# A hybrid decoder layer on eight cores: the two tiles of memory tokens are transposed by DMA instead of by TensorE

## The chip, the cores and the metric

The kernel runs on one Trainium2 chip, on 8 cores at once. Every core does the same program on its own share of the query rows, and no core waits for another. The time of a run is the device time of the slowest core in microseconds (us). The engines of a core are TensorE (PE, with its weight loads PEld), VectorE (DVE), ScalarE (ACT), GpSimd (POOL) and SyncE (SP); PE multiplies, DVE and ACT move results out of PSUM and compute on them, and SP, POOL and ACT issue DMA transfers.

## The reference

One trunk layer and a final norm are computed for x of 8192 x 2048 and 256 memory tokens of the same width:

```
proj = rmsnorm(x, norm_g) @ w_in                 # split in conv, FoX and memory parts
u    = causal_depthwise_conv(cv_a * sigmoid(cv_b), 31 taps); layernorm, silu, @ w_conv_pw, * silu(gate)
fox  = causal attention, 8 heads of 128, logits biased by a running sum of log-sigmoid; * silu(gate)
mk, mv = split(rmsnorm(mem, mem_norm_g) @ w_mem_kv)
ymem = softmax(mq @ mk.T * scale) @ mv, 4 heads of 128, 256 memory tokens;   * silu(gate)
out  = rmsnorm(x + concat(conv, fox, ymem) @ w_out, final_g)
```

What the change touches is in the line of mk and mv: `rmsnorm(mem, mem_norm_g)`, 256 x 2048, must stand with its 2048 channels on the partitions before it can be multiplied by `w_mem_kv`.

## The kernel before, in words

The program has two parts. The first (lines 321 to 989, the functions named `p2_...`) works on a core's own 1024 rows, on 256 halo rows and on the 256 memory rows: norm, transposes, all projections of the own rows, the convolution, the memory attention. The second (`p4_...`) goes over all 8192 rows in 16 chunks, makes K and V of each and sweeps the FoX attention; after it comes the output projection. The order of the work in the first part is written out by hand in the list `oslots` (lines 434 to 528), and each engine walks the same list and takes its own share of each slot.

**Tiles.** The rows come as 12 tiles of 128 rows: 0 to 7 own, 8 and 9 halo, 10 and 11 memory (`NTL` is 12). For tile t, SP loads `xb` (line 593), ACT squares and sums it (L765, L767), and DVE writes the normed tile `hb[t % 4]` in bf16, 128 x 2048 (L895, slot `N`, semaphore `s_h`). In slot `T`, PE transposes the tile in two halves of 8 transposes of 128 x 128 (L663) into PSUM banks (`pT` for even tiles, `pSm` for odd ones), and ACT (L773, even tiles) or DVE (L911, odd tiles) copies each half to its place: `hTo` for own rows, `hTh` for the halo, `hmT` for the memory. Slots T 10 and T 11 stand between the last convolution projection (L752) and the first group of gate projections `fg` (L743).

**Projections.** Slot `A` is one accumulation of 16 matmuls over the channels into one of four PSUM banks `pmo`; accumulation n can start once accumulation n - 4 has been copied out (L706). Kinds: `b` and `a` (convolution inputs), `fg`, `mg` (gates), `mq`, `mk`, `mv` (memory query, key, value), `q`, `g`. Behind T 11 come 8 accumulations `fg`, 4 `mq`, 2 `mk` (the first that read `hmT`, L745), 4 `mq`, 2 `mk`, 2 `mv` (L747), and so on. ACT copies out `fg` (L846), `mq` (L837), `mk` (L839) and `mv` (L842).

**The folds.** Between these copies ACT also scales 16 pieces of the V weights for the second part: slot `FV` k multiplies a loaded piece `xp[k % 3]` by the norm gain (L790). Three stand ahead of T 10. Then one stands behind each of the copies of the `fg` accumulations 1, 4 and 7, and one behind each copy of the eight `mq` accumulations that follow. I call them fold 0 to fold 15. The pieces come over a ring of three buffers, load k of SP (L579, `ring_load`): load k waits for fold k - 3.

**The weights** of the projections come over POOL's DMA queue (L612), 2 x 512 KB for each group, into six buffers; each load waits until the old group in its buffer is used up.

**The convolution.** Slot `CV` a to b: 31 taps for each of 4 channel tiles, 124 instructions of about 1.3 us on DVE (L884), which write `acc`, 128 x 4 x 1024 in f32. Slot CV 16 to 110 stands right behind T 11. `acc` lies on the bytes of `hb`: `acc`'s channel tiles 2 and 3 on `hb[2]` and `hb[3]`, which hold the two memory tiles. The last taps, 110 to 124, stand between slots `MP` (memory attention, L688 on PE, L920 and L924 on DVE), and the sums for the layer norm (slot `LA`, L939, then `lm`, L725) come after MP 8.

Of the kernel before, what the change touches and what calls it, by code (L numbers as in the profile page):

```python
# [219 lines left out]
def build_nc():  # L220
# [30 lines left out]
    out = nc.dram_tensor("out", [NJ * 128, D], F32, kind="ExternalOutput").ap()  # L251
# [5 lines left out]
    with es:  # L257
        def sem(name):
            return es.enter_context(nc.semaphore(name))
# [62 lines left out]
        with p2:  # L322
# [6 lines left out]
            hb = [at(f"hb_{i}", [128, D], BF16, A_X1 + 4096 * i) for i in range(4)]  # L329
# [4 lines left out]
            hTh = at("hTh_1", [128, 16, 256], BF16, A_V)  # L334
# [33 lines left out]
            def on_scalar(t, half):  # L368
                return t % 2 == 0 or (t, half) == (3, 1)
# [3 lines left out]
            d_convw, d_wpw, d_grep, d_mg, d_ident = sem("d_convw"), sem("d_wpw"), sem("d_grep"), sem("d_mg"), sem("d_ident")  # L373
            d_wb = [[sem(f"d_wb{i}{h}") for h in range(2)] for i in range(6)]
            d_gsp = [sem("d_gsp0"), sem("d_gsp1"), sem("d_gsp2")]
            GB = (0, 1, 0, 2)
# [8 lines left out]

            NTL = 12

            def tile_src(t):
# [6 lines left out]
            def tile_dst(t, half):  # L395
                k = slice(half * 8, half * 8 + 8)
                if t < 8:
                    return hTo[:, k, t * 128:(t + 1) * 128]
                if t < 10:
                    return hTh[:, k, (t - 8) * 128:(t - 7) * 128]  # L400
                return hmT[:, k, (t - 10) * 128:(t - 9) * 128]

            def tr_evac(t, half):

                act = on_scalar(t, half)
                n = sum(on_scalar(*v) == act for v in itertools.product(range(NTL), range(2)) if v <= (t, half))
                return (s_trA if act else s_trV), n
# [7 lines left out]
            oslots = []  # L415
# [49 lines left out]
            for t in range(2):  # L465
                for qc in range(3):
# [3 lines left out]
                    if t == 1:  # L470
                        oslots.append(("FV", fv))
                        fv += 1
            oslots += [("T", 10), ("T", 11), ("CV", 16, 110)]
            for wi in range(4, 16):
# [70 lines left out]
            def nacc(kind):  # L545

                return max(n for n, a in enumerate(accs) if a[0] == kind) + 1
# [28 lines left out]
            def ring_load(e, it, src):  # L576
                if it >= 3:
                    e.wait_ge(*item_done(it - 3))
                e.dma_start(out=xp[it % 3][:], in_=src).then_inc(d_xp[it % 3], 16)  # L579
# [4 lines left out]
            def p2_sync(e):  # L584
# [17 lines left out]
                e.dma_start(out=negm[:], in_=negm_d).then_inc(d_const, 16)  # L602
                for k in range(16):
                    ring_load(e, k, w_in[k * 128:(k + 1) * 128, C_V:C_V + 1024])
                for q in range(8):
# [36 lines left out]
            def p2_tensor(e):  # L642
# [7 lines left out]
                for slot in oslots:  # L650
# [14 lines left out]
                    elif slot[0] == "MS":  # L665
                        a = slot[1]
                        qc, hh = a // 4, a % 4
                        if a == 0:
                            e.wait_ge(*nev("mv"))
                            e.wait_ge(*tr_evac(11, 1))  # L670
                        for mt in range(2):
# [4 lines left out]
                    elif slot[0] == "MP":  # L676
# [4 lines left out]
                        if r >= 2:  # L681
                            e.wait_ge(s_ym, 2 * (r - 2) + 2)
                        else:
                            e.wait_ge(*tr_evac(10, 1))
                        for i in range(2):
# [5 lines left out]
                    elif slot[0] == "A":  # L691
# [23 lines left out]
                        if kind == "mk":  # L715
                            e.wait_ge(*tr_evac(10, 1))
                            e.wait_ge(*tr_evac(11, 1))
                        if kind == "ymt":
# [142 lines left out]
            def p2_vector(e):  # L861
# [25 lines left out]
                for slot in oslots:  # L887
# [39 lines left out]
                    elif slot[0] == "CV":  # L927
                        e.wait_ge(d_convw, 32)
                        e.wait_ge(*ev_of[max(m for m, a in enumerate(accs) if a[:2] == ("a", 1))])
                        if slot[2] >= 110:  # L930
                            e.wait_ge(*ev_of[nacc("a") - 1])
                        conv(slot[1], slot[2])
                    elif slot[0] == "LA":
# [681 lines left out]
```

## Time and profile before

| | us |
|---|---|
| median of 3 runs | 1626.31 |
| lowest and highest of the runs | 1626.18 and 1779.76 |
| the profiled execution | 1626.6 |
| its span, first to last instruction, slowest core (core 7) | 1625.0 |
| spans of the eight cores | 1614.2 to 1625.0 |
| PE busy | 1595.7 (98% of the span) |
| ACT busy | 916.9 (56%) |
| DVE busy | 755.2 (46%) |

The span begins with about 40 us in which loads and norms go ahead of the first projections. From there on PE hardly pauses. The busy shares of ACT and DVE are means over stages that differ: in the first part, between 100 and 240 us, DVE is busy for more than nine tenths of the time with the convolution, while the DMA engines are busy nearly all the time as well. All times of a view count from the start of the span of the core that it shows; where no core is named it is core 7, the slowest.

### The profile page before, as it was taken

To read this page: it belongs to the slowest core of one execution; us is meant where nothing else is said; L and a number is where in the kernel's file an instruction comes from. 1 tells how busy PE (TensorE), PEld (TensorE's weight loads), DVE (VectorE), ACT (ScalarE), POOL (GpSimd) and SP (SyncE) were. 2 spreads that over 40 slices of the span, in tenths; PEclk is the share of its full clock that TensorE was granted. 3 is DMA by queue.
4 is the path that set the end of the run, shared out by engine and by line. 5 is a ranking of instruction groups with operands and counts; after the bars stand their busy time and mean duration, and the time that the engine had idled before them with its cause. 6 is when DMAs were issued, how large, how long until landed. Compare 5 with 4: busy or idle time off the path is not lost.

```text
span 1625.0 us, 33118 instructions; the slowest of 8 cores (1614.2 to 1625.0 us)
## 1 busy us (share of the span) xinstructions
PE 1595.7 (98%) x10952; PEld 966.0 (59%) x10952; DVE 755.2 (46%) x1748; ACT 916.9 (56%) x1809; POOL 132.3 (8%) x270
## 2 busy tenths in 40 slices
PE   7999999999999999999999999999999999999998
PEld 4465884455656565656565656566565655655444
DVE  5389997622433443334333433443343344342344
ACT  6544343633868777777686868665564643422432
POOL 1011100030000000000000000000001025611000
PEclk9999999999999999999999999999999999999999
DMA  9989975675506060506060615235162451559442
GB/s 247 222 173 208 204 165 91 143 198 136 143 12 151 15 149 15 143 15 150 15 144 14 163 25 134 48 116 113 45 150 43 128 103 62 118 92 204 179 144 90
DMA packets 52295, 191.21 MB, mean 118 GB/s; under 512 B 8356, under 2 KB 13092, under 8 KB 44836
## 3 DMA queue, kind: packets, MB, share of 16 engines
q0 software_dynamic: 13792, 65.54, 25.0%
q1 hardware_dynamic: 33750, 119.09, 22.9%
q10 hardware_dynamic: 4592, 4.46, 0.8%
q8 instruction: 98, 1.61, 0.4%
q14 instruction: 63, 0.52, 0.1%
HBM read 242.02 MB, written 12.58 MB: 157 GB/s over the span
## 4 chain that ended last, share of the span: by engine, by line
PE 92%; DMA 4%; ACT 1%; issue 1%; DVE 1%; SPq 0%; POOL 0%; ACTq 0%; DVEq 0%; POOLq 0%
PE pm L1203 27%; PE pm L1189 26%; PE pmm L749 9%; PE pO L1256 8%; PE pS L1234 7%; PE pm L1283 6%; PE pmm L743 5%; DMA wb<-w_pack 2%; DMA xp<-x_all 1%; DMA xb<-x_own 1%; PE pmm L752 1%; DMA xp<-w_in 1%; PE pmm L747 0%; PE pmm L745 0%; PE pmm L734 0%
## 5 line engine op out<-in xcount | busy, mean ns | idle before, releaser
L1189 PE MATMUL pm<-wv,xT 128*128 128x384 bf16 (+1 forms) x3072 | 514.5, 309 | 0.0
L1203 PE MATMUL pm<-xT,wk 128*128 128x512 bf16 x2048 | 504.7, 379 | 0.0
L1189 PEld LDWEIGHTS pm<-wv,xT 128*128 128x128 bf16 x3072 | 285.4, 98 | 117.0
L1362 ACT ACTIVATE P<-pS,bnd,rstd 128x384 bf16<-128x384 f32 (+3 forms) x376 | 224.0, 602 | 198.2 <-PE pS L1234 114.5
L1356 ACT ACTIVATE P<-pS,bdg,rstd 128x128 bf16<-128x128 f32 x392 | 179.2, 457 | 185.6 <-PE pS L1234 168.0
L1203 PEld LDWEIGHTS pm<-xT,wk 128*128 128x128 bf16 x2048 | 184.5, 98 | 149.2
L1256 PEld LDWEIGHTS pO<-V,P 128*128 128x128 bf16 x2192 | 178.2, 98 | 115.2 <-issue 6.8
L1256 PE MATMUL pO<-V,P 128*128 128x129 bf16 x2192 | 241.2, 221 | 1.1 <-DVE P L1468 0.7
L1359 ACT ACTIVATE P<-pS,bnd,rstd 128x384 bf16<-128x384 f32 (+2 forms) x392 | 239.4, 611 | 0.0
L1234 PE MATMUL pS<-qT,KT 128*128 128x384 bf16 (+3 forms) x712 | 235.0, 330 | 1.8 <-ACT P L1359 1.2
L1393 DVE CAST KT<-pm 128x512 bf16<-128x512 f32 x128 | 88.4, 691 | 236.6 <-PE pm L1203 236.5
L1387 DVE TENSOR_SCALAR V<-pm,rstd 128x384 bf16<-128x384 f32 (+1 forms) x192 | 109.7, 572 | 183.9 <-PE pm L1189 183.8
L749 PE MATMUL pmm<-hTo,wb 128*128 128x512 bf16 x768 | 173.4, 382 | 3.2 <-DMA wb<-w_pack 2.5
L884 DVE SCALAR_TENSOR_TENSOR acc<-uext,convw,acc 128x1024 f32<-128x1024 f32 x120 | 154.0, 1284 | 11.8 <-DVE acc L884 0.5
L303 ACT ACTIVATE xp<-xp 128x1024 f32<-128x1024 f32 x128 | 134.6, 1052 | 18.8 <-DMA xp<-x_all 18.7
L1468 DVE TENSOR_TENSOR P<-P,dmask 128x128 bf16<-128x128 bf16 x384 | 82.6, 221 | 131.7 <-ACT P L1356 130.5
L749 PEld LDWEIGHTS pmm<-hTo,wb 128*128 128x128 bf16 x768 | 74.7, 98 | 91.3 <-issue 8.3
L1234 PEld LDWEIGHTS pS<-qT,KT 128*128 128x128 bf16 x712 | 70.7, 99 | 63.4 <-issue 7.3
L1457 DVE SCALAR_TENSOR_TENSOR O<-O,fac,pO 128x387 f32<-128x387 f32 (+2 forms) x176 | 94.6, 538 | 0.3
L1145 POOL DMA_DIRECT2D xT<-x_t x30 | 16.0, 536 | 940.7 <-PE pm L1203 940.7
L743 PE MATMUL pmm<-wb,hTo 128*128 128x256 bf16 x768 | 84.3, 273 | 1.1 <-ACT mkT L839 1.1
L743 PEld LDWEIGHTS pmm<-wb,hTo 128*128 128x128 bf16 x768 | 75.0, 98 | 10.2 <-issue 1.5
(193 smaller groups left out, 1051.9 us busy)
## 6 DMA issues: line engine op xcount, KB each, us to landing
xp<-x_all SPq DMA_DIRECT2D x128, 512.0 KB, 4.6
xT<-x_t POOLq DMA_DIRECT2D x32, 1024.0 KB, 11.6
wb<-w_pack POOLq DMA_DIRECT2D x44, 512.0 KB, 15.2
xp<-w_in SPq DMA_DIRECT2D x32, 512.0 KB, 8.2
xb<-x_own SPq DMA_DIRECT2D x8, 1024.0 KB, 12.6
xo<-x_own SPq DMA_DIRECT2D x8, 1024.0 KB, 6.2
out<-obuf SPq DMA_DIRECT2D x14, 512.0 KB, 2.7
wv<-w_out POOLq DMA_DIRECT2D x8, 512.0 KB, 20.4
```

The lines of the kernel that those rows point to most:

```text
L303: e.activation(out=xp[it % 3][:], in_=xp[it % 3][:], func=AF.Square, accum_out=ssq[:, t // 4 % 2, 2 * (t % 4) + half:2 * (t % 4) + half + ...
L743: inst = e.matmul(out=pm_[:, 0:GW], lhsT=hTo[:, k, t * 128:(t + 1) * 128], rhs=w_[:, k, :], start=(k == 0), stop=(k == 15))
L749: inst = e.matmul(out=pm_[:], lhsT=w_t[:, t, k, :], rhs=hTo[:, k, qc * 512:(qc + 1) * 512], start=(k == 0), stop=(k == 15))
L884: cv.inc(e.scalar_tensor_tensor(out=a_ct, in0=uext[:, ct, :, 2 + k:130 + k], scalar=convw[:, ct, k:k + 1], in1=a_ct, op0=ALU.mult, op1=ALU ...
L1189: inst = e.matmul(out=pm[gi % 2][:, 0:w], lhsT=x_[:, k, i * 128:(i + 1) * 128], rhs=wv[:, k, c0:c0 + w], start=(k == 0), stop=(k == 15))
L1203: inst = e.matmul(out=pm[gi % 2][:], lhsT=wk[:, k, h * 128:(h + 1) * 128], rhs=x_[:, k, :], start=(k == 0), stop=(k == 15))
L1234: e.matmul(out=pS[t % 2][:, 0:128 * width_of(c, p, kt)], lhsT=KT[c % 2][:, h, kt * 128:(kt + 1) * 128], rhs=q_, start=True, stop=True).the ...
L1256: inst = e.matmul(out=pO[t // 4 % 2][:, bk, c0:c0 + 129], lhsT=P[t % NPB][:, s * 128:(s + 1) * 128], rhs=V[c % 2][:, kt, h, :], start=(kt ...
L1356: inst = e.activation(out=P[t % NPB][:, 0:128], in_=pS[t % 2][:, 0:128], func=AF.Exp, bias=bdg[c % 2][:, kt, h:h + 1], scale=r_)
L1359: inst = e.activation(out=P[t % NPB][:, 128:128 * w], in_=pS[t % 2][:, 128:128 * w], func=AF.Exp, bias=bnd[c % 2][:, kt, h:h + 1], scale=r_)
L1362: inst = e.activation(out=P[t % NPB][:, 0:128 * w], in_=pS[t % 2][:, 0:128 * w], func=AF.Exp, bias=bnd[c % 2][:, kt, h:h + 1], scale=r_)
L1387: e.tensor_scalar_mul(out=V[n % 2][:, i, 3 * cg:3 * cg + nh, 0:128], in0=pm[gi % 2][:, 0:nh * 128].rearrange("p (h d) -> p h d", d=128), s ...
```

## The change

PE no longer transposes tiles 10 and 11, and ACT and DVE no longer copy them out of PSUM. SP issues a DMA transpose for each of them, from `hb` straight to `hmT`, as soon as the normed tile is written (`s_h`), and with a semaphore of its own (`d_tx`). The two stand in SP's program behind ring loads 0 to 2 and ahead of ring load 3. The waits move with it: the first `mk` accumulation waits for both transfers instead of the copies, and so does DVE ahead of the convolution's taps 16 to 110, since these overwrite `hb`. The memory attention's waits on the PSUM banks are now for tiles 8 and 9, whose copies are the last ones there.

```diff
--- before.py
+++ after.py
@@ -372,6 +372,7 @@
             d_xb = [sem(f"d_xb{i}") for i in range(4)]
             d_convw, d_wpw, d_grep, d_mg, d_ident = sem("d_convw"), sem("d_wpw"), sem("d_grep"), sem("d_mg"), sem("d_ident")
             d_wb = [[sem(f"d_wb{i}{h}") for h in range(2)] for i in range(6)]
+            d_tx = [sem("d_tx0"), sem("d_tx1")]
             d_gsp = [sem("d_gsp0"), sem("d_gsp1"), sem("d_gsp2")]
             GB = (0, 1, 0, 2)
             d_ycs, d_yms, d_wfst = sem("d_ycs"), sem("d_yms"), sem("d_wfst")
@@ -384,6 +385,7 @@
             s_ms, s_mex, s_mpv, s_mrec, s_ym = sem("s_ms"), sem("s_mex"), sem("s_mpv"), sem("s_mrec"), sem("s_ym")
 
             NTL = 12
+            NTP = 10
 
             def tile_src(t):
                 if t < 8:
@@ -396,14 +398,12 @@
                 k = slice(half * 8, half * 8 + 8)
                 if t < 8:
                     return hTo[:, k, t * 128:(t + 1) * 128]
-                if t < 10:
-                    return hTh[:, k, (t - 8) * 128:(t - 7) * 128]
-                return hmT[:, k, (t - 10) * 128:(t - 9) * 128]
+                return hTh[:, k, (t - 8) * 128:(t - 7) * 128]
 
             def tr_evac(t, half):
 
                 act = on_scalar(t, half)
-                n = sum(on_scalar(*v) == act for v in itertools.product(range(NTL), range(2)) if v <= (t, half))
+                n = sum(on_scalar(*v) == act for v in itertools.product(range(NTP), range(2)) if v <= (t, half))
                 return (s_trA if act else s_trV), n
 
 
@@ -470,7 +470,7 @@
                     if t == 1:
                         oslots.append(("FV", fv))
                         fv += 1
-            oslots += [("T", 10), ("T", 11), ("CV", 16, 110)]
+            oslots += [("CV", 16, 110)]
             for wi in range(4, 16):
                 kind = groups[wi][0]
                 n0 = len(oslots)
@@ -601,6 +601,10 @@
                 e.dma_start(out=nsel[:], in_=nsel_d).then_inc(d_const, 16)
                 e.dma_start(out=negm[:], in_=negm_d).then_inc(d_const, 16)
                 for k in range(16):
+                    if k == 3:
+                        for t in (10, 11):
+                            e.wait_ge(s_h, t + 1)
+                            e.dma_start_transpose(out=hmT[:, :, (t - 10) * 128:(t - 9) * 128], in_=hb[t % 4][:]).then_inc(d_tx[t - 10], 16)
                     ring_load(e, k, w_in[k * 128:(k + 1) * 128, C_V:C_V + 1024])
                 for q in range(8):
                     ring_load(e, 16 + q, x_piece(q))
@@ -667,7 +671,7 @@
                         qc, hh = a // 4, a % 4
                         if a == 0:
                             e.wait_ge(*nev("mv"))
-                            e.wait_ge(*tr_evac(11, 1))
+                            e.wait_ge(*tr_evac(9, 1))
                         for mt in range(2):
                             if a > 0:
                                 e.wait_ge(s_mex, 2 * (a - 1) + mt + 1)
@@ -681,7 +685,7 @@
                         if r >= 2:
                             e.wait_ge(s_ym, 2 * (r - 2) + 2)
                         else:
-                            e.wait_ge(*tr_evac(10, 1))
+                            e.wait_ge(*tr_evac(8, 1))
                         for i in range(2):
                             jq = 2 * half + i
                             for mt in range(2):
@@ -713,8 +717,8 @@
                             e.wait_ge(*tr_evac(8, 1))
                             e.wait_ge(*tr_evac(9, 1))
                         if kind == "mk":
-                            e.wait_ge(*tr_evac(10, 1))
-                            e.wait_ge(*tr_evac(11, 1))
+                            e.wait_ge(d_tx[0], 16)
+                            e.wait_ge(d_tx[1], 16)
                         if kind == "ymt":
                             if t == 0:
                                 e.wait_ge(s_ym, 32)
@@ -929,6 +933,8 @@
                         e.wait_ge(*ev_of[max(m for m, a in enumerate(accs) if a[:2] == ("a", 1))])
                         if slot[2] >= 110:
                             e.wait_ge(*ev_of[nacc("a") - 1])
+                            e.wait_ge(d_tx[0], 16)
+                            e.wait_ge(d_tx[1], 16)
                         conv(slot[1], slot[2])
                     elif slot[0] == "LA":
                         e.wait_ge(d_gsp[2], 16)
```

On PE (slots T 8 to the first `mk`) the order was, and is now:

```order
27 L749 MATMUL pmm<-hTo_80,wb_84 128x512 x32
28 L752 MATMUL pmm<-hTh_87,wb_84 128x240 x16
29 L663 MATMUL pT<-ident_43,hb_76 128x128 x16
30 L663 MATMUL pSm<-ident_43,hb_77 128x128 x16
31 L743 MATMUL pmm<-wb_85,hTo_80 128x256 x128
32 L749 MATMUL pmm<-hTo_80,wb_86 128x512 x64
33 L745 MATMUL pmm<-hmT_94,wb_81 128x256 x32
```

```order
27 L753 MATMUL pmm<-hTo_80,wb_84 128x512 x32
28 L756 MATMUL pmm<-hTh_87,wb_84 128x240 x16
29 L747 MATMUL pmm<-wb_85,hTo_80 128x256 x128
30 L753 MATMUL pmm<-hTo_80,wb_86 128x512 x64
31 L749 MATMUL pmm<-hmT_94,wb_81 128x256 x32
```

The 32 transposes have gone, and 12 accumulations (8 `fg`, 4 `mq`) stand between the place where they were and the first reader of `hmT`. On SP, around ring loads 0 to 5, the order is now:

```order
25 L579 DMA xp_62<-w_in 128x1024
26 L579 DMA xp_63<-w_in 128x1024
27 L579 DMA xp_64<-w_in 128x1024
28 L607 DMA_TRANSPOSE hmT_94<-hb_76 128x16x128 [waits s_h]
29 L607 DMA_TRANSPOSE hmT_94<-hb_77 128x16x128 [waits s_h]
30 L579 DMA xp_62<-w_in 128x1024 [waits s_fdA]
31 L579 DMA xp_63<-w_in 128x1024 [waits s_fdA]
32 L579 DMA xp_64<-w_in 128x1024 [waits s_fdA]
```

Two transfers are put in, and ring load 3 (row 30) and all that come after it stand behind them in SP's queue. On DVE, between the last normed tile and the convolution's taps from 16 on, first before and then now:

```order
51 L969 TENSOR_TENSOR uext_97<-pmm,uext_97 128x8x30 [waits s_omm]
52 L969 TENSOR_TENSOR uext_97<-pmm,uext_97 128x4x128 [waits s_oevA,s_omm] x2
53 L969 TENSOR_TENSOR uext_97<-pmm,uext_97 128x8x30 [waits s_oevA,s_omm]
54 L911 COPY hmT_94<-pSm 128x8x128 [waits s_tr] x2
55 L884 SCALAR_TENSOR_TENSOR acc_78<-uext_97,convw_106,acc_78 128x1024 [waits d_convw,s_oevV,s_cv]
56 L884 SCALAR_TENSOR_TENSOR acc_78<-uext_97,convw_106,acc_78 128x1024 [waits s_cv] x14
```

```order
52 L975 TENSOR_TENSOR uext_97<-pmm,uext_97 128x4x128 [waits s_oevA,s_omm] x2
53 L975 TENSOR_TENSOR uext_97<-pmm,uext_97 128x8x30 [waits s_oevA,s_omm]
54 L888 SCALAR_TENSOR_TENSOR acc_78<-uext_97,convw_106,acc_78 128x1024 [waits d_convw,s_oevV,d_tx0,d_tx1,s_cv]
55 L888 SCALAR_TENSOR_TENSOR acc_78<-uext_97,convw_106,acc_78 128x1024 [waits s_cv] x14
```

The two copies have gone, and the first tap behind them now waits for both transfers as well.

## Rows read from the trace of the kernel before

**Rows 1.** The page: busy time of PE; the chain that ended last, by engine.

```profile
PE 1595.7 (98%) x10952; PEld 966.0 (59%) x10952; DVE 755.2 (46%) x1748; ACT 916.9 (56%) x1809; POOL 132.3 (8%) x270
...
PE 92%; DMA 4%; ACT 1%; issue 1%; DVE 1%; SPq 0%; POOL 0%; ACTq 0%; DVEq 0%; POOLq 0%
```

**Rows 2.** The chain of waits, 84 to 200 us: start us, us, what.

```profile
111.41 0.89 PE pT L663 x16
112.31 0.89 PE pSm L663 x16
113.20 0.06 issue
113.26 14.13 PE pmm L743 x128
...
141.20 3.49 PE pmm L745 x32
...
166.09 0.36 ACT mkT L839
```

**Rows 3.** Who waited for whom, PE, 104 to 282 us: us in total, times, longest.

```profile
PE pmm L743 <- ACT mkT L839: 1.1, 1, 1.1
PE pmm L725 <- DVE mean L939: 0.8, 1, 0.8
```

**Rows 4.** Timeline of ACT: start us, us, work [idle before <-releaser].

```profile
109.80 3.50 ACT L790 ACTIVATE wv<-xp,gcol 128x1024 bf16<-128x1024 f32 x3 [9.18 <-DMA xp<-w_in]
...
117.29 1.14 ACT L790 ACTIVATE wv<-xp,gcol 128x1024 bf16<-128x1024 f32 x1
118.75 0.38 ACT L846 ACTIVATE gfs<-pmm 128x256 bf16<-128x256 f32 x1 [0.33 <-PE pmm L743]
...
165.03 1.15 ACT L790 ACTIVATE wv<-xp,gcol 128x1024 bf16<-128x1024 f32 x1 [3.02 <-DMA xp<-w_in]
166.09 0.63 ACT L839 CAST mkT<-pmm 128x256 bf16<-128x256 f32 x2
```

**Rows 5.** Timeline of DVE, the same columns.

```profile
107.46 2.35 DVE L895 SCALAR_TENSOR_TENSOR hb<-xb,ss,mgrep 128x2048 bf16<-128x2048 f32 x1 [0.17 <-DVE ss L892]
...
114.53 1.28 DVE L911 COPY hmT<-pSm 128x1024 bf16<-128x1024 bf16 x2
115.73 20.72 DVE L884 SCALAR_TENSOR_TENSOR acc<-uext,convw,acc 128x1024 f32<-128x1024 f32 x15
```

**Rows 6.** DMA issues in 110.9 to 111.5 us (ring load 3): KB each, us to landing.

```profile
xp<-w_in SPq DMA_DIRECT2D x1, 512.0 KB, 4.8
```

**Rows 7.** The same in 129.6 to 130 (ring load 8) and 127.9 to 128.1 us.

```profile
xp<-w_in SPq DMA_DIRECT2D x1, 512.0 KB, 12.5
...
gscr<-gfs ACTq DMA_DIRECT2D x1, 512.0 KB, 18.5
```

**Rows 8.** Stretches: length, busy PE, PEld, DVE, ACT, POOL, PEclk, DMA share, GB/s.

```profile
107.00:110.00 3.00, 3.00 (x17) 1.55 (x16) 2.72 (x4) 0.20 (x1) 0.00 (x0) 1.00 0.89 291
110.00:112.00 2.00, 2.00 (x28) 1.94 (x27) 1.90 (x3) 2.00 (x2) 0.05 (x1) 1.00 0.17 68
...
118.00:128.00 10.00, 10.00 (x91) 8.66 (x89) 9.27 (x8) 3.77 (x8) 0.07 (x1) 1.00 1.02 233
128.00:132.00 4.00, 4.00 (x21) 1.77 (x19) 3.69 (x4) 2.21 (x3) 0.99 (x2) 1.00 0.68 142
134.00:166.00 32.00, 31.50 (x194) 18.74 (x192) 29.70 (x24) 12.02 (x16) 4.22 (x8) 1.00 1.00 215
```

**Rows 9.** Tile `xp`, 60 to 240 us: min, median, max of its loads.

```profile
DMA to landing us min/median/max: 3.4/11.8/24.6
```

**Rows 10.** Who waited for whom, DVE, 244 to 276.2 us.

```profile
DVE rec L920 <- PE pT L688: 5.5, 7, 3.2
```

**Rows 11.** Spans of single cores and their granted clock.

```profile
core 1: 1622.6 us, clock 0.995
...
core 7: 1625.0 us, clock 0.997
```

## The prediction

> **What bounds the kernel.** I read the page first. PE is busy for 98% of the span and makes up 92% of the chain that ended last [rows 1]. So a microsecond taken from PE is a microsecond of the run, if what PE waits for next comes a microsecond earlier too. The chain of waits around the change is PE alone: 16 transposes of tile 10, 16 of tile 11, a pause of 0.06 us, the `fg` accumulations [rows 2]. The waits of PE from 104 to 282 us are two: 1.1 us for ACT's copy of `mk` and 0.8 us for DVE's sum `mean` [rows 3]. These are the places where an earlier PE could get nothing. The first is the tighter: on ACT, fold 13 starts at 165.03 after 3.02 us of waiting for its ring load, and the copy of `mk` that frees PE's bank stands behind it [rows 4]. So PE is held there by DMA. From 134 to 166 us the DMA engines have a share of 1.00, from 118 to 128 us 1.02; only in 110 to 112 us (0.17) and 128 to 132 us (0.68) is there room [rows 8].
>
> **Off PE.** The chain gives 0.89 us for each tile of 16 transposes [rows 2], so 1.78 us. They lie on the path: 111.41 to 113.20, and nothing ends in between that PE would otherwise wait for. `fg` would start at 111.47.
>
> **Off ACT and DVE.** DVE loses two copies, 115.73 - 114.53 = 1.20 us [rows 5]; ACT loses two copies of `hmT` ahead of the `fg` copies, about 2 us. Neither bounds there: ACT's next wait is the fold's, DVE's is below. I count nothing for them.
>
> **Onto SP and the DMA queue.** Two transfers of 512 KB. The normed tile 11 is written at 107.46 + 2.35 = 109.81 [rows 5], tile 10 some 6 us earlier. Both stand behind ring loads 0 to 2 in the queue, and fold 0 waited for the first of these until 109.80 [rows 4]; so neither transfer moves before about 110. How long one takes no row shows. Bounds for 512 KB: the fastest ring load landed in 3.4 us [rows 9], and ACT's store `gscr`, which goes in short packets, in 18.5 us [rows 7]. Both together, on one queue, are then done at T = 110 + 3.4 = 113.4 (if they overlap) to 110 + 37 = 147. I take T = 115: just then the engines are nearly empty, and 1 MB at the 291 GB/s of 107 to 110 us [rows 8] is 3.6 us, with over a microsecond for issue and completion. It is nearer to the lower end because the source and the target are SBUF and no other load is under way until 112.
>
> By the Trainium skill ("DMA: Bandwidth & Descriptors", section "Latency and other measured facts") a DMA transpose runs at 261 GB/s with a non-contiguous middle dimension; by that 1 MB is an estimated 4.0 us, and the sum is the same.
>
> **What waits for T.** Three things.
> 1. *PE, first `mk`.* At 141.20 - 1.78 = 139.4 [rows 2]. Covered for T = 115, by 24 us. It would cost from T = 139 on.
> 2. *DVE, taps from 16.* DVE is free at 114.53 [rows 5]. Its chain then runs without a pause to the memory attention, where it waits 5.5 us in all for PE before the layer norm's sums [rows 10]. PE comes 1.78 us earlier, so DVE may start at 115.73 + 5.5 - 1.78 = 119.4 without harm; at 121.2 the gain is gone, and each microsecond after that is one lost. T = 115 costs nothing.
> 3. *The ring.* Load 3 was issued at 111.0 and landed 4.8 us after it [rows 6]. It now lands near T + 4.8. Fold 3 takes 1.14 us, a copy of `fg` 0.38 us [rows 4], and both stand ahead of the bank that PE's seventh `fg` accumulation wants at 111.47 + 6 x 1.77 = 122.1 (8 accumulations take 14.13 [rows 2]). So fold 3 may start at 120.5; PE stops for T + 4.8 - 120.5 = T - 115.7. At T = 115 it just fits; the gain of 1.78 is used up at T = 117.5. This is the tightest of the three.
>
> **What is late next.** Even where load 3 is in time, 1 MB more has to pass before the folds have caught up. Of its 3.6 us, the room in 110 to 112 us takes 2 x 0.83 = 1.7 and that in 128 to 132 us 4 x 0.32 = 1.3 [rows 8]; 0.6 us is left over. From 134 us on there is no room, so fold 13 comes at 165.03 + 0.6, and PE, which arrives 1.78 us earlier, waits for it. Its pause grows from 1.1 to 1.1 + 1.78 + 0.6 = 3.5 us. The sum at that point, and from there to the end, since PE carries a delay through the second part: -1.78 + 1.78 + 0.6 = +0.6 us. The profiled execution took 1626.6, its span 1625.0, 1.6 outside; the median of the runs, 1626.3, is 0.3 below it. So **1626.6 + 0.6 = 1627.2 us**. Core 7 sets the time; core 1 is 2.4 us shorter [rows 11], so it does not take over.
>
> **The rivals.**
> - *The ring keeps up (0.2).* POOL's weight loads, which share the engines with the ring, hang on PE and come 1.78 us earlier too, so the folds may as well. For: ring load 3 had only needed 4.8 us. Against: share 1.00 for 32 us, and fold 13's own wait. All 1.78 us would stay: 1626.6 - 1.8 = 1624.8.
> - *My case (0.4)*: the gain ends in the pause at `mk`. Between no lateness and all of the 3.6 us it spans 1626.6 to 1630.2.
> - *Middling transposes (0.2)*: 4 to 12 us each, T = 118 to 135, PE held in `fg` by fold 3. Net T - 117.5: +0.5 to +17.5, so 1627 to 1644. At 7.5 us each T = 125 and the time is 1634. For: `gscr`, the other transfer in short pieces, and ring load 8, issued beside it, which took 12.5 us [rows 7].
> - *Slow transposes, slower than before (0.2).* The transfer is worked off piece by piece without the sixteen engines side by side. The place is SP's queue: loads 3 to 5 stand behind it, ACT behind fold 3, PE behind ACT, DVE behind its own wait. It decides from 118 on and at the upper bound, 18.5 us each, T = 147: PE stops for 147 - 115.7 = 31.3 us after the sixth `fg` accumulation, net +29.5, so 1656. Such a pause also costs clock on PE afterwards, which no row here prices. Beyond 20 us each (T = 150) it passes +32.5 us, which is 2%. Against: at 512 KB in 18.5 us, that is 28 GB/s for a queue that moved several times this.
>
> Of this last case the Trainium skill ("VectorE: DVE Perf Modes", section "The three transpose paths") says that a 128 x 128 transpose in bf16 takes 1309 ns by DMA and 390 ns on TensorE. That speaks against the change: 32 of them one after the other are an estimated 42 us, T = 152, and the sum would be some +34 us, 1661; only if they run side by side does it agree with the other page. TensorE's time here is 0.89 us for 16, far below 390 ns each.
>
> **Range and chances.** A measurement here tells about 2%, 32 us, from no change. The first three cases lie within 2% and hold 0.8; of the slow one I put half beyond. Faster by over 2% is out of reach, since 1.78 us is all that comes off: 0.01. Slower by over 2%: 0.10. Within: 0.89. The range goes from under the full gain, 1624.3, to the upper bound of the transfer, 1656. It leaves out the slow half of the last case and little else.
>
> **What would show it.** Right: no transposes on PE between the last L752 and the first L743, and `fg` starting 1.8 us earlier; both DMA transposes landed by 116; DVE's first tap at 115; ring load 3 landed by 120 and no PE pause in `fg`; PE's wait for the `mk` copy of about 3.5 us on core 7. Wrong: a PE pause between 118 and 125 us that ends with fold 3 (the transposes are slower than 117.5 allows); DVE idle for `d_tx` beyond 119.4; the `mk` pause still 1.1 us and the whole second part 1.8 us earlier (the ring kept up); or a T above 139, with PE waiting at the first `mk`.

## The result: 7 us slower, and where they went

| | us |
|---|---|
| median before (6 runs of this comparison) | 1626.53 |
| median after (6 runs, 1632.15 to 1635.60) | 1633.54 |
| ratio after to before | 1.0043, 95% interval 1.0033 to 1.0054 |
| predicted | 1627.2 (1624.3 to 1656.0) |

Medians are over all runs; a few runs were disturbed, with some cores at a lower clock and a longer time, and the ratios with their intervals leave these out. The change makes the kernel slower by 0.43%. That is inside the 2% and inside the range, but it is not the case that I had forecast. It lies nearest to the rival with middling transposes.

Each of the eight cores has its own luck with loads at the start, and the slowest core is another one from run to run: core 7 in the profile before, core 2 in the profile after. So I compare times within one core, and use one number over all cores: the start of the second part, which is the first matmul `pm<-wv,xT` (L1189 before), as a mean over the eight cores. It was 340.9 us before (338.3 to 344.9) and is 347.2 us after (341.9 to 352.8): +6.3 us. So most of the loss of 7 us has been taken by then. This mean is read from one execution of each kernel. Three kernels whose programs are the same up to 238 us (before, and e11 and e12 below) gave 340.9, 340.2 and 341.8, so a difference of less than about 1.6 us in it says little.

The page of the profile after (core 2), the rows that answer to [rows 1], and its DMA packets:

```profile
span 1633.2 us, 32921 instructions; the slowest of 8 cores (1618.2 to 1633.2 us)
...
PE 1589.4 (97%) x10781; PEld 965.7 (59%) x10920; DVE 754.3 (46%) x1746; ACT 914.2 (56%) x1807; POOL 132.6 (8%) x270
...
DMA packets 56454, 192.25 MB, mean 118 GB/s; under 512 B 12516, under 2 KB 17252, under 8 KB 48996
...
PE 85%; DMA 6%; issue 3%; DVE 3%; ACT 2%; SPq 1%; another core or an unknown queue 0%; POOL 0%; DVEq 0%; ACTq 0%; POOLq 0%
```

PE falls from 92% of the chain to 85%. The packets under 512 B rise from 8356 to 12516: the two transposes go in some 2080 short pieces each, 1 MB in runs of 256 bytes.

The waits of PE from 100 to 345 us (us in total, times, longest), against the two of [rows 3]:

```profile
PE pmm L747 <- ACT gfs L850: 7.3, 1, 7.3
PE pmm L747 <- DVE uext L975: 1.9, 1, 1.9
PE pmm L747 <- ACT mkT L843: 1.7, 1, 1.7
PE pmm L729 <- DVE mean L945: 0.8, 1, 0.8
```

The first two are new. Follow the larger one backwards. First the timeline of PE (start, length, work, idle before and releaser), then that of ACT, SP and DVE:

```profile
112.17 10.64 PE L747 MATMUL pmm<-wb,hTo 128*128 128x256 bf16 x96 [1.85 <-DVE uext L975]
130.07 5.63 PE L747 MATMUL pmm<-wb,hTo 128*128 128x256 bf16 x32 [7.27 <-ACT gfs L850]
```

```profile
115.45 0.85 ACT L850 ACTIVATE gfs<-pmm 128x256 bf16<-128x256 f32 x2
128.51 1.15 ACT L794 ACTIVATE wv<-xp,gcol 128x1024 bf16<-128x1024 f32 x1 [12.21 <-DMA xp<-w_in]
129.57 0.91 ACT L850 ACTIVATE gfs<-pmm 128x256 bf16<-128x256 f32 x3
```

```profile
103.02 15.05 SPq L607 DMA_TRANSPOSE hmT<-hb  x2
118.16 40.72 SPq L579 DMA_DIRECT2D xp<-w_in  x11
```

```profile
111.62 1.91 DVE L975 TENSOR_TENSOR uext<-pmm,uext 128x240 f32<-128x240 f32 x4
127.36 20.72 DVE L888 SCALAR_TENSOR_TENSOR acc<-uext,convw,acc 128x1024 f32<-128x1024 f32 x15 [13.83 <-DMA hmT<-hb]
```

PE runs exactly six `fg` accumulations (96 matmuls) and stops for 7.27 us. ACT had copied out two and then waited 12.21 us for the piece of fold 3. That piece is ring load 3, and SP could not issue it before 118.16, because from 103.02 on its queue was taken up for 15.05 us by the two transposes. What each took to issue and to land stands in the rows of tile `hmT`:

```profile
L607 SPq DMA_TRANSPOSE hmT<-hb x2: 6840/7468/8097, 103.0 to 111.2; - x2
...
DMA to landing us min/median/max: 11.7/13.8/16.0
```

On cores 0, 5 and 6 the second transpose held SP's queue for only 1.7 to 3.0 us. Ring load 3 was issued there at 111.4 to 112.2 us, hardly later than the 111.0 of core 7 before, and PE stopped all the same, for 1.3 to 3.3 us. On the other five cores it was issued at 117.6 to 121.9, and the stops are 3.8 to 7.3 us.

After the stop there is a second price. The columns are those of [rows 8]; the granted clock is the third number from the right:

```profile
127.00:130.00 3.00, 0.00 (x0) 0.00 (x0) 2.54 (x2) 1.49 (x3) 0.00 (x0) 0.55 1.04 415
130.00:133.00 3.00, 2.92 (x14) 2.10 (x15) 2.69 (x4) 1.79 (x4) 0.00 (x0) 0.50 0.81 228
133.00:136.00 3.00, 2.95 (x22) 2.28 (x21) 2.79 (x3) 0.58 (x2) 0.00 (x0) 0.81 0.54 173
```

PE had been idle since 122.8. Read in steps of 1 us, the granted clock is 1.00 up to 127, 0.50 from 128 to 134 and 1.00 again from 135. So PE comes back at half of its clock, the 1.2 GHz level, and the 32 matmuls behind the stop take 5.63 us instead of a quarter of the 14.13 for 128 [rows 2], 3.53: 2.1 us more. The six other cores with stops of 3.1 to 5.3 us came back at half clock too, and the same 32 matmuls took 5.0 to 6.1 us; on core 0, with a stop of 1.3, the clock stayed at 1.00.

The account for core 2, before to after: its second part started at 341.0 and starts at 352.8, +11.8 us. PE reached the end of its last L752 work 1.2 us later (109.1 and 110.3, the luck of the start). The 1.78 us of transposes are gone and 1.85 of a new wait have come, 0.1. The stop is 7.3, the clock 2.1, the pause at `mk` grows from 0.6 to 1.7. Together 1.2 + 0.1 + 7.3 + 2.1 + 1.1 = 11.8. In the mean over the eight cores the stop is 4.1 us, the clock 1.7, the pause at `mk` grows by 0.2, and the new wait (1.7) stands for the transposes (1.8): 5.9 of the 6.3 us. The rest is not accounted for.

### The profile page after: what moved, and what is told of

Its sections match the earlier page's. It is cut to its first block, busy times and chain, and to the rows that moved or that the text cites. A ratio compares the mean times of both kernels' runs of the same rounds, so it can differ in the third digit from the quotient of the medians.

```text
span 1633.2 us, 32921 instructions; the slowest of 8 cores (1618.2 to 1633.2 us)
## 1 busy us (share of the span) xinstructions
PE 1589.4 (97%) x10781; PEld 965.7 (59%) x10920; DVE 754.3 (46%) x1746; ACT 914.2 (56%) x1807; POOL 132.6 (8%) x270
## 2 busy tenths in 40 slices
DMA packets 56454, 192.25 MB, mean 118 GB/s; under 512 B 12516, under 2 KB 17252, under 8 KB 48996
## 4 chain that ended last, share of the span: by engine, by line
PE 85%; DMA 6%; issue 3%; DVE 3%; ACT 2%; SPq 1%; another core or an unknown queue 0%; POOL 0%; DVEq 0%; ACTq 0%; POOLq 0%
PE pm L1209 25%; PE pm L1195 25%; PE pO L1262 8%; PE pS L1240 7%; PE pmm L753 7%; PE pm L1289 6%; PE pmm L747 5%; DMA xp<-x_all 2%; DMA wv<-w_out 2%; DMA xp<-w_in 2%; SPq L607 1%; DVE acc L888 1%; DMA xb<-x_own 1%; DVE hb L899 1%; PE pmm L738 0%
## 5 line engine op out<-in xcount | busy, mean ns | idle before, releaser
L1209 PE MATMUL pm<-xT,wk 128*128 128x512 bf16 x1979 | 493.4, 379 | 3.6
L1240 PE MATMUL pS<-qT,KT 128*128 128x384 bf16 (+3 forms) x676 | 221.3, 327 | 1.5 <-ACT P L1365 0.8
L753 PE MATMUL pmm<-hTo,wb 128*128 128x512 bf16 x747 | 171.8, 384 | 2.3 <-DVE hTo L915 1.3
L888 DVE SCALAR_TENSOR_TENSOR acc<-uext,convw,acc 128x1024 f32<-128x1024 f32 x120 | 154.0, 1284 | 25.3 <-DMA hmT<-hb 13.8
L1474 DVE TENSOR_TENSOR P<-P,dmask 128x128 bf16<-128x128 bf16 x384 | 82.8, 221 | 130.1 <-ACT P L1362 128.7
L753 PEld LDWEIGHTS pmm<-hTo,wb 128*128 128x128 bf16 x768 | 75.1, 99 | 88.9 <-issue 6.3
```

Source lines behind the costliest of these rows:

```text
L753: inst = e.matmul(out=pm_[:], lhsT=w_t[:, t, k, :], rhs=hTo[:, k, qc * 512:(qc + 1) * 512], start=(k == 0), stop=(k == 15))
L888: cv.inc(e.scalar_tensor_tensor(out=a_ct, in0=uext[:, ct, :, 2 + k:130 + k], scalar=convw[:, ct, k:k + 1], in1=a_ct, op0=ALU.mult, op1=ALU ...
L1209: inst = e.matmul(out=pm[gi % 2][:], lhsT=wk[:, k, h * 128:(h + 1) * 128], rhs=x_[:, k, :], start=(k == 0), stop=(k == 15))
L1240: e.matmul(out=pS[t % 2][:, 0:128 * width_of(c, p, kt)], lhsT=KT[c % 2][:, h, kt * 128:(kt + 1) * 128], rhs=q_, start=True, stop=True).the ...
```

## The experiments

Two theories of the loss to begin with. **S**: SP takes long to issue a transpose and ring load 3 stands behind both. **D**: DVE's wait for the transposes ahead of tap 16 is what costs; on core 2 it stands idle for 13.8 us. A third, **E**, came from the 1.9 us row: fg's first accumulation goes into the bank of the `a` accumulation four before it, and DVE copies that out late.

### e1, DVE waits later (against D)

```diff
-            oslots += [("CV", 16, 110)]
+            oslots += [("CV", 16, 62), ("CV", 62, 110)]
...
-                        if slot[2] >= 110:
+                        if slot[2] >= 62:
                             e.wait_ge(*ev_of[nacc("a") - 1])
+                        if slot[1] >= 62:
                             e.wait_ge(d_tx[0], 16)
                             e.wait_ge(d_tx[1], 16)
```

> The changed kernel, but DVE waits for the two DMA transposes only ahead of tap 62, the first that writes over the memory tiles, not ahead of tap 16. Theory S (SP): the time is lost because SP takes 7 to 8 us to issue each transpose and ring load 3 stands behind both, so fold 3 on ACT is late and PE stops in fg. It expects the PE stop in fg unchanged, DVE's first tap of 16 at about 114 us instead of 120 to 127, and the time unchanged: 1633 +- 1.5 us. Theory D (DVE): the time is lost by DVE's wait for the transposes. It expects the loss of about 7 us to go: 1626.5.

Measured: 1634.17 us, ratio to before 1.0038 (1.0026 to 1.0050). DVE and then the waits of PE, core 1:

```profile
113.27 20.73 DVE L888 SCALAR_TENSOR_TENSOR acc<-uext,convw,acc 128x1024 f32<-128x1024 f32 x15 [0.17 <-DVE uext L976]
```

```profile
PE pmm L747 <- ACT gfs L850: 6.6, 1, 6.6
PE pmm L747 <- DVE uext L976: 1.9, 1, 1.9
```

DVE no longer waits, and the time stays with the changed kernel's. D is out as the cause there. On core 2 of the changed kernel tap 16 came 14.0 us later than before (127.4 against 113.4), and that was free, since DVE had 5.5 us to spare [rows 10] and PE itself was late, by 11.8 us at the start of the second part.

### e2, both transposes behind ring load 5

```diff
                 for k in range(16):
-                    if k == 3:
+                    if k == 6:
                         for t in (10, 11):
```

> The changed kernel, but SP issues both transposes behind ring load 5 instead of ahead of ring load 3; DVE still waits ahead of tap 16. Theory S: PE's stop in fg (3 to 7 us, and the slower clock after it) goes, and nothing else is dear: 1627 to 1629. With S and D both at work, each where it comes last: the transposes start at about 113.5 and are down at about 130, DVE starts tap 16 some 9 us later than it can bear (121.2), so PE waits for the layer norm's sums and the time is again 1634 to 1637, with a PE wait of some 9 us near 285 us and none in fg.

Measured: 1641.59 us, ratio 1.0077 (1.0052 to 1.0103). The stop in `fg` has gone, as S says, and something dearer has come. DVE's first tap behind the wait, then the waits of PE, core 1:

```profile
136.70 4.06 DVE L888 SCALAR_TENSOR_TENSOR acc<-uext,convw,acc 128x1024 f32<-128x1024 f32 x3 [22.44 <-DMA hmT<-hb]
```

```profile
PE pT L692 <- DVE ymem L928: 11.7, 1, 11.7
PE pmm L747 <- DVE uext L975: 1.9, 1, 1.9
PE pmm L753 <- ACT mkT L843: 1.8, 1, 1.8
PE pmm L749 <- ACT mqT L841: 1.5, 1, 1.5
```

Here D is at work. The transposes are down at 136.7, DVE starts 15.5 us behind the 121.2 that the prediction gave as the point where DVE begins to cost, and PE waits 11.7 us for it, though earlier than I had thought (at the third `MP`, which waits until DVE has read the results of the first, and not at the sums). I had expected 1634 to 1637; it is 5 us more. Three things that I had not counted stand in the trace. The transposes were down at 126.1 to 136.7 on the cores, later than my 130 on six of them. The ring's later loads added waits of up to 2.8 us each. And PE came out of this stop at half clock as well: the 16 matmuls behind it took 5.88 us, the next 16 of the same kind 3.62.

```profile
266.48 5.88 PE L753 MATMUL pmm<-hTo,wb 128*128 128x512 bf16 x16
272.86 3.62 PE L753 MATMUL pmm<-hTo,wb 128*128 128x512 bf16 x16
```

### e3, both edits

The edits of e1 and e2 together.

> Both edits: transposes behind ring load 5, DVE waits only ahead of tap 62. If S and D together are the whole loss, it is gone: 1626.5 to 1629, no PE stop in fg, DVE's tap 16 at about 114; what is left is a longer PE wait for the copy of mk (ring loads 6 and on come some us later), up to 3 us. If the loss lay in the transposed bytes taking the DMA engines for themselves, it stays at about 1633.

Measured: 1630.4 and 1629.7 us, two comparable executions and so no interval. The second part starts at 345.2 in the mean, against 340.9 before. Of the 6.3 us of the changed kernel about 2 are won back, not all, and the upper end of what I expected is missed by a microsecond. On cores 0 and 6, where no ring wait is seen and only the 1.9 us for `uext` is new, the second part starts at 339.3; on the others at 344.9 to 350.1. The waits of PE, core 5:

```profile
PE pmm L749 <- ACT mqT L841: 2.0, 1, 2.0
PE pmm L747 <- DVE uext L976: 1.9, 1, 1.9
PE pmm L753 <- ACT mkT L843: 1.2, 1, 1.2
PE pmm L753 <- ACT mqT L841: 1.0, 1, 1.0
PE pmm L751 <- ACT mqT L841: 1.0, 1, 1.0
```

What stays is E's 1.9 us and the ring again, now at folds 6 and on: SP is taken up by the transposes from 112.6 to 129.7 on this core. One large stop has been cut into small ones.

### e4 and e8, plain copies in the same place

e4 copies the same 512 KB in the same runs of 256 bytes, e8 in rows of 4 KB.

```diff
-   e.dma_start_transpose(out=hmT[:, :, (t - 10) * 128:(t - 9) * 128], in_=hb[t % 4][:]).then_inc(d_tx[t - 10], 16)
+   e.dma_start(out=hmT[:, :, (t - 10) * 128:(t - 9) * 128], in_=hb[t % 4][:].rearrange("p (k c) -> p k c", c=128)).then_inc(d_tx[t - 10], 16)    # e4
+   e.dma_start(out=hmT[:].rearrange("p k c -> p (k c)")[:, (t - 10) * 2048:(t - 9) * 2048], in_=hb[t % 4][:]).then_inc(d_tx[t - 10], 16)    # e8
```

> The changed kernel with two plain DMA copies in place of the DMA transposes, in the same place of SP's queue, the same 512 KB each in the same runs of 256 bytes; hmT then holds the memory tiles untransposed. If the transposing itself is slow (SP's issue, or the crossbar), issue falls to about 0.5 us, landing to 3 to 6 us, T to about 115, the PE stop in fg goes, and the time is 1626.5 to 1628. If it is the short packets, issue stays at several us each and T near 122 to 127, and the time stays at 1632 to 1634.

> The changed kernel with two plain DMA copies of 512 KB each in the place of the transposes, as in e4, but into rows of 4 KB instead of runs of 256 bytes; hmT then holds the memory tiles untransposed. If it is the short pieces that cost in e4 (landing 6 to 14 us, a PE stop in fg of 1 to 4 us), landing of the second falls to 3 to 6 us and the stop goes: second part of the cores starts within 1 us of before. If it is the backlog of the queue or the bytes, it is as e4.

Measured: e4 1630.6 and 1628.0 us (again two comparable executions, no interval); e8 1625.37 us, ratio 0.9991 (0.9982 to 1.0001). The rows of tile `hmT` and PE's wait, e4 (core 5), then e8 (core 3):

```profile
L607 SPq DMA_DIRECT2D hmT<-hb x2: 692/1992/3291, 103.8 to 109.6; - x2
...
DMA to landing us min/median/max: 11.0/12.7/14.4
...
PE pmm L747 <- ACT gfs L850: 4.2, 1, 4.2
```

```profile
L607 SPq DMA_DIRECT2D hmT<-hb x2: 464/494/525, 104.4 to 108.4; - x2
...
DMA to landing us min/median/max: 6.2/7.5/8.9
...
PE pmm L747 <- DVE uext L975: 1.9, 1, 1.9
```

| on the eight cores | issue of one, us | landing, us | stop in `fg`, us | second part, mean |
|---|---|---|---|---|
| DMA transposes (changed kernel) | 1.7 to 9.2 | 7.7 to 16.1 | 1.3 to 7.3 | 347.2 |
| plain, 256 B runs (e4) | 0.7 to 3.3 | 5.7 to 14.4 | 0.9 to 4.2 | 345.3 |
| plain, 4 KB rows (e8) | 0.5 to 0.6 | 3.3 to 12.0 | 0, once 1.4 | 340.8 |

So neither of e4's two expectations is right, it lies between them: of the 6.3 us lost, the same bytes in rows of 4 KB cost none, the short runs about 4.5, and the transposing itself some 2 more. These 2 us are near the scatter of the mean; but the mean stop falls too (4.1, 2.6 and 0.2 us in the three kernels), and both times of e4 lie below all six of the changed kernel. The expectation of e8 held for the start of the second part; its second copy landed in 3.3 to 8.9 us, on three cores later than the 6 expected. S is thus only the smaller part of the cause. The short pieces come first, and not by SP's issue: in e4 ring load 3 was issued at 107.9 to 112.9 us on the eight cores, on core 5 it was issued at 112.9 and took 13.2 us to land (the one of [rows 6] took 4.8), and PE stopped for 4.2. That the pieces ahead of it hold the DMA engines is my reading of that. The Trainium skill ("DMA: Bandwidth & Descriptors", section "Why small descriptors are slow (HBM only)") says that copies within SBUF do not suffer from small pieces. Here, among other traffic, e4 and e8 differ in nothing else, and the measurement decides.

### e5, e6, e7, the transposes for nothing

e5 leaves out the moving of the memory tiles altogether (GpSimd fills `hmT` with a constant at the start). e6 also moves two taps of DVE; e7 is the kernel before with this move alone (there slots T 10 and T 11 stay ahead of `CV`).

```diff
                             if gi == 1:
                                 n = 3 * t + qc
-                                if n < 3:
+                                if n < 2:
                                     conv(6 if n == 0 else 10 + 2 * n, 12 + 2 * n)
...
-            oslots += [("CV", 16, 110)]
+            oslots += [("CV", 14, 110)]
```

> The changed kernel without the two transposes: the memory tiles are not moved to hmT at all (GpSimd fills it with a constant early), so neither PE nor a DMA does this work and DVE has no wait for it. The prediction's step: 1.78 us of PE go and nothing else ends there, so 1.8 us come off, less what the mk wait takes back: 1624.8 to 1626.5. Theory E (eviction): fg's first accumulation waits for DVE to copy a convolution accumulation out of its bank, work the 32 transposes had covered; PE waits 1.9 us there, nothing is gained even with the transposes for nothing: 1626.5, PE wait for uext 1.9 us, mk wait as before.

> As e5, and DVE does the convolution taps 14 and 15 behind the four last copies of uext instead of ahead of them, so that these copies come 2.7 us earlier. Theory E: PE's wait of 1.9 us ahead of fg goes, and the 1.8 us come off: 1624.8. If it was not that wait, the time is e5's.

> The kernel before with the same move of taps 14 and 15 alone. PE's pause ahead of fg was 0.06 us there, so theory E expects no change: 1626.5. If moving the taps is worth something by itself, it shows here.

| | median us | ratio to before, 95% | second part, mean |
|---|---|---|---|
| e5, nothing moved | 1626.45 | 0.9995 (0.9986 to 1.0005) | 340.9 |
| e6, and taps 14, 15 later | 1623.74 | 0.9979 (0.9970 to 0.9989) | 339.5 |
| e7, before with taps later | 1626.01 | 0.9997 (0.9988 to 1.0006) | 339.9 |

The waits of PE in e5 (core 0), and PE's timeline around the same place in e6 (core 2):

```profile
PE pmm L744 <- DVE uext L970: 1.9, 1, 1.9
PE pmm L744 <- ACT mkT L840: 1.8, 1, 1.8
```

```profile
108.69 1.80 PE L753 MATMUL pmm<-hTh,wb 128*128 128x240 bf16 x16
110.33 14.14 PE L744 MATMUL pmm<-wb,hTo 128*128 128x256 bf16 x128
```

E holds. Taking the transposes away for nothing gains nothing: PE waits 1.9 us for DVE's eviction, on all eight cores. Once DVE makes that eviction ahead of two taps, the `fg` accumulations start as the last halo accumulation (L752 before, L753 here) ends and the time falls, while the same move without the removal (e7) changes nothing clear of noise. By its interval e6 is 1.8 to 4.9 us faster than the kernel before, and the 1.8 that E expects is the lower end of that; what lies beyond is not accounted for, and the starts of the second part (339.5 against 339.9 and 340.9) are too close to each other to price it. In the kernel before, the 32 transposes filled this very hole. DVE and PE there, core 7:

```profile
112.71 1.91 DVE L969 TENSOR_TENSOR uext<-pmm,uext 128x240 f32<-128x240 f32 x4
```

```profile
113.26 3.00 PE L743 MATMUL pmm<-wb,hTo 128*128 128x256 bf16 x26
```

The first of the four copies starts at 112.71 and takes 0.40 us, and `fg` starts 0.55 us after its start. On all eight cores of the kernel before this distance is 0.54 to 0.55 us, and on core 2 of the changed kernel, where PE is seen to wait, it is 0.55 too (111.62 and 112.17). So DVE's copy already set the start of `fg` before the change.

### e9 and e10, the change made cheap

e9: tile 10's transpose ahead of ring load 3, tile 11's behind ring load 5, DVE's waits as in e1, taps as in e6. e10: tile 10 by DMA ahead of ring load 3, tile 11 on PE as before, the rest as in e9.

```diff
-                    if k == 3:
-                        for t in (10, 11):
+                    if k in (3, 6):        # e9;  e10: k == 3 and t = 10 alone
+                        t = 10 if k == 3 else 11
...
-            oslots += [("CV", 16, 110)]
+            oslots += [("CV", 14, 62), ("CV", 62, 110)]     # e10: ("T", 11) ahead of them
```

> Both tiles by DMA, made as cheap as the findings allow: tile 10's transpose stands ahead of ring load 3 (its data is there 6 us before that load is due), tile 11's behind ring load 5; DVE waits for them only ahead of tap 62; taps 14 and 15 stand behind the last uext copies. If the stop in fg, DVE's wait and the eviction wait were all there is, PE keeps its 1.8 us and the time is near e6's 1623.7. If the transposes' own issue and bytes still delay the ring (loads 6 on, the mk wait), it is 1625 to 1628; above 1629 something else costs.

> Only tile 10 is transposed by DMA, ahead of ring load 3; tile 11 goes through PE as before. DVE waits for the transfer only ahead of tap 62, taps 14 and 15 behind the uext copies. Half the PE work goes (0.89 us) and SP is blocked for one issue of 7 to 8 us from 103 on, so ring load 3 is hardly late: 1625.7. If it gives more than 1627, one transpose alone already delays the ring.

Measured: e9 1630.32 us, ratio 1.0016 (1.0004 to 1.0028). By the ratio that is 1629, above the 1625 to 1628 that I expected. SP, then ACT, then PE, e9, core 3:

```profile
102.33 9.98 SPq L607 DMA_TRANSPOSE hmT<-hb  x1
112.42 1.67 SPq L579 DMA_DIRECT2D xp<-w_in  x3
```

```profile
123.28 1.15 ACT L794 ACTIVATE wv<-xp,gcol 128x1024 bf16<-128x1024 f32 x1 [7.61 <-DMA xp<-w_in]
```

```profile
124.84 6.22 PE L747 MATMUL pmm<-wb,hTo 128*128 128x256 bf16 x32 [5.16 <-ACT gfs L850]
```

Ring load 3 is issued at 112.4, hardly later than before, and still is not there until 123.3. The first transpose's pieces stand ahead of it and land only at 117.9 (102.3 + 15.6); so the backlog on the DMA engines, and not SP's issue, is what I take to hold it. Moving one transpose behind ring load 5 is not enough.

e10 took 1623.78 us, ratio 0.9986 (0.9977 to 0.9996). By the ratio it is faster than the kernel before by 2.3 us (0.7 to 3.7), more than the 0.9 I expected, and it is the only complete version here whose interval lies below 1. I can't say that this is PE's 0.89 us: four of its cores still stop in `fg` for 2.3 to 3.8 us, and the second part starts at 341.2 in the mean, no earlier than before. What differs is the second part. It lasts 1122 us from first to last `pm<-wv,xT` on one core of each pair (0 and 1, 2 and 3, ...), and on the later core of a pair 1126.5 to 1127.2 before, but 1122.4 to 1125.6 in e10, where on three of the four pairs the two start further apart (3.1 to 6.9 us against 2.0 to 3.0). The 14 kernels profiled here have 56 such pairs, and they agree: in the 35 whose cores start at most 3.0 us apart, one core of the pair takes 1125.3 to 1128.7 us; in the 8 that start 5.9 us or more apart, it takes 1122.1 to 1123.3. So a core that came late enough had up to 4 us less to run in the second part. That is a correlation; its cause was not tried.

### e11 and e12, the price in a quiet stretch

The kernel before, with two transfers more that nothing uses, from `hTo` into a weight buffer that is free, behind the ring load at 238 us: transposes in e11, plain copies in runs of 256 bytes in e12.

> The kernel before with two more DMA transposes of 512 KB each that nothing uses, issued by SP at about 238 us, where the DMA engines have a share of 0.24 and SP has no load due for 50 us. It prices a transpose by itself. If the 7 to 8 us of issue in the changed kernel were the backlog of the queue, issue falls to under 2 us and landing to 3 us; if SP makes the pieces out one by one, issue stays at 7 to 8 us each and the second lands 15 us after the first was issued. The time stays at 1626.5.

> As e11 with plain copies of the same 512 KB in runs of 256 bytes. If short runs are what costs, it lands as late as e11's; if transposing costs, issue is about 0.7 us and landing 3 to 5 us.

Single executions, 1623.56 and 1627.15 us, too few to say anything of the time. The issues on SP (ns) and the landing, e11 (core 5), then e12 (core 7):

```profile
L612 SPq DMA_TRANSPOSE wb<-hTo x2: 3657/3722/3787, 236.3 to 240.0; - x2
...
wb<-hTo SPq DMA_TRANSPOSE x2, 7.1
```

```profile
L612 SPq DMA_DIRECT2D wb<-hTo x2: 692/1827/2962, 236.6 to 237.4; - x2
...
wb<-hTo SPq DMA_DIRECT2D x2, 512.0 KB, 6.6
```

Neither of the two expectations for e11 is right. Over the eight cores a transpose takes SP 3.4 to 4.6 us in this quiet stretch. In the changed kernel it took 6.8 to 9.2 in 13 of 16 cases, and 1.7 to 3.0 for the second tile on cores 0, 5 and 6, less than in quiet; so what share of the issue time is the transpose's own and what share the backlog's stays open. It lands in 7.1 us, hardly later than a plain copy in the same runs (6.6). That agrees with e12's first case, that the short runs make the landing; the transposing shows in the issue, where the first plain copy takes 0.69 us.

## Why the prediction was right, and where it was not

The forecast said no change within 2%, with 1627.2 as the time and a range to 1656. The measured 1633.5 is in the range and within 2%, but the way there failed in two steps. That the number holds is owed to a range 32 us wide and to the smallness of all the amounts, not to the case that I gave the most weight. Two of the signs that I had named for being wrong came: a PE pause in `fg` that ends with fold 3 (122.8 to 130.1 on core 2), and DVE idle for the transposes beyond 119.4.

1. **"Nothing ends in between that PE would otherwise wait for"** is the step that failed first. The gain of 1.78 us did not exist. Before, PE's pause ahead of `fg` was 0.06 us [rows 2], because 1.78 us of transposes covered a wait of 1.85. The trace of before had it: the first of DVE's four `uext` copies (112.71, shown under e5) ends at 113.1, just as PE has done its transposes at 113.20 [rows 2], and `fg` goes into the bank that it frees, by the rule of four banks in line 706. I had looked at what PE waited for and not at what it would wait for. e5 and e6 show the step alone.
2. **T = 115** was mis-sized. DVE's first tap gives T: 116.2 to 127.4 on the eight cores, 127.4 on the slowest. I took the rate of a stretch of long rows, 291 GB/s, for pieces of 256 bytes. One transfer landed in 7.7 to 16.1 us, which is inside my bounds of 3.4 and 18.5, and the nearer row was `gscr` in short packets, 18.5 [rows 7], which I had set aside. The estimate from the 261 GB/s of the Trainium skill ("DMA: Bandwidth & Descriptors", section "Latency and other measured facts"), 4 us for 1 MB, does not agree either: 7.1 us for 512 KB in quiet are 74 GB/s from issue to landing. The estimate from the 1309 ns for a 128 x 128 block of the Trainium skill ("VectorE: DVE Perf Modes", section "The three transpose paths"), 42 us for 32 blocks one after the other, is too dear: on core 2 both tiles were down 24.3 us after the first issue (103.0 to 127.4), 0.76 us for each block, and in quiet 16 blocks landed in 7.1 us, 0.44 each.
3. **The ring is the tightest of the three waits, and PE stops in `fg` behind fold 3**: right, and the place, the number of six accumulations and the order of the three are as predicted. The size was not: T - 115.7 gives 11.7 us on core 2, and it was 7.3. Fold 3 started 1.2 us after T, not 4.8, for load 3 had been issued at 118.16, 9.2 us ahead of T; and PE reached `fg` at 112.17, 0.7 later than the 111.47 of the sum. 11.7 - 3.6 - 0.7 is 7.3 within rounding.
4. **DVE costs only beyond 119.4 to 121.2**: right where it could be seen. In the changed kernel DVE started beyond 121.2 on five cores, and e1 shows that this cost nothing, PE being late itself; in e2, 15.5 us beyond, PE waits 11.7 for it.
5. **The pause at `mk` takes an earlier PE's gain back**: in the changed kernel there was no gain to take. But in e6, where PE does come early, this pause adds up to 7.2 us over the eight cores, against 0.9 to 3.6 in the five kernels whose `fg` starts no earlier (before, e5, e7, e11, e12). The mechanism is there; 0.9 us per core against 0.1 to 0.5 means that it takes part of the 1.78 and not all.
6. **The clock behind a stop**, which the slow rival named without a price: 2.1 us behind a stop of 7.3, and 1.7 us in the mean over the cores.

The rival with middling transposes gave 4 to 12 us each and T - 117.5 (its T for 12 us each is 134 and not 135). With the T of core 2 that is +9.9, with the others' -1.3 to +6.9; the second part starts 6.3 later in the mean. Its mechanism, PE held in `fg` by fold 3, is what happened, with a chance of 0.2. That its 9.9 comes so near to core 2's 9.5 (0.1 + 7.3 + 2.1) is luck: the stop was 4.4 less than its sum, the gain of 1.8 that it counts did not exist, and the clock's 2.1 is not in it.

## What to carry to other kernels

Before crediting a gain for work taken off the bounding engine, ask what the next instruction would have waited for at that earlier time: here it was a PSUM bank that another engine frees, and the work removed had covered that wait to within 0.1 us. A transfer moved onto a queue costs whoever stands behind it: look for the load that is due next on the same queue, and price the transfer by rows with pieces of the same size, not by the rate of long rows. When half of a change is cheap and half is dear, try the half: one tile by DMA (e10) was no loss where two (e9) were.

## What the runs showed of the hardware

- A DMA transpose of 128 x 2048 bf16 within SBUF goes in pieces of 256 bytes, holds SP's queue for 3.4 to 4.6 us when the DMA engines are quiet (e11) and 6.8 to 9.2 in 13 of 16 cases when they are not, but 1.7 to 3.0 in the other three, and lands in 7.1 us against 7.7 to 16.1.
- Copies within SBUF are sensitive to the length of their runs while other queues are busy: 256 bytes against 4 KB moved the start of the second part by 4.5 us, for 1 MB in all.
- SP's issue time is not a constant: the same plain copy of 256-byte runs took 0.69 us as the first and 1.5 to 3.3 as the second (e4; 2.8 to 3.3 in e12).
- A stop of 7.3 us was followed by PE's granted clock at half for about 6.8 us, 4.1 of them with PE at work. On all seven cores with stops of 3.1 to 7.3 us the 32 matmuls behind the stop took 1.5 to 2.6 us longer than their 3.53; behind the stop of 1.3 us the clock stayed up.
- With cores 0 and 1, 2 and 3, and so on as pairs, one core's second part took 1125.3 to 1128.7 us where the pair started it within 3.0 us of each other, and 1122.1 to 1123.3 where they were 5.9 us or more apart; the other core's took 1122.
